# Gate sums ahead of an output projection: four banks, a block half in pieces, another order of sigmoids and weight halves

**Trace summary.** How to read it: one execution, slowest core, us unless ns; L and a number is a source line. 1 busy time by engine, 2 the same in 40 slices (tenths; PEclk the granted TensorE clock), 3 DMA queues, 4 the chain that set the end, 5 groups by cost and what they waited for, 6 DMA issues and landing times. The chain is left out here.

```text
span 2786.6 us, 36177 instructions
## 1 busy us (share of the span) xinstructions
PE 2652.3 (95%) x14103; PEld 2328.7 (84%) x14103; DVE 1429.4 (51%) x2272; ACT 983.9 (35%) x1816; POOL 109.0 (4%) x225
## 2 busy tenths in 40 slices
PE   7998797999899999999799999999999999999998
PEld 7887565888789888788699999999978888888887
DVE  5873463432311365466676666677644444544444
ACT  4231123332322344344355546565531112211211
POOL 0003001000000001000000000000000000000001
PEclk9999899999999999999899999999999999999999
DMA  5444987354452556578853653474473333633232
GB/s 167 128 139 123 260 189 235 110 179 161 146 163 81 187 160 205 176 288 322 287 170 122 216 193 121 138 256 148 140 231 91 97 100 91 211 95 98 82 81 68
DMA packets 371572, 449.48 MB, mean 161 GB/s; under 512 B 83789, under 2 KB 311437, under 8 KB 369036
## 3 DMA queue, kind: packets, MB, share of 16 engines
q1 hardware_dynamic: 343388, 409.12, 46.3%
q0 software_dynamic: 9152, 29.40, 3.3%
q10 hardware_dynamic: 18864, 8.65, 1.1%
HBM read 295.16 MB, written 151.94 MB: 160 GB/s over the span
## 5 line engine op out<-in xcount | busy, mean ns | idle before, releaser
L2935 DVE TENSOR_TENSOR s_xs<-s_xs,s_ps_acc 128x1024 f32<-128x1024 f32 x136 | 165.9, 1221 | 388.4 <-PE s_ps_acc L83 388.4
L81 PE MATMUL banks<-s_ops,s_w 128*128 128x384 f32 (+1 forms) x960 | 314.2, 327 | 13.1 <-DVE s_part L2646 8.0
L82 PE MATMUL banks<-s_ops,s_w 128*128 128x384 f32 (+1 forms) x960 | 313.5, 327 | 0.0
L83 PE MATMUL banks<-s_ops,s_w 128*128 128x384 f32 (+1 forms) x960 | 313.4, 326 | 0.0
L81 PE MATMUL s_ps_acc<-s_w,s_a_halves 128*128 128x512 f32 x728 | 283.2, 389 | 0.0
L82 PE MATMUL s_ps_acc<-s_w,s_a_halves 128*128 128x512 f32 x728 | 283.2, 389 | 0.0
L83 PE MATMUL s_ps_acc<-s_w,s_a_halves 128*128 128x512 f32 x728 | 283.2, 389 | 0.0
L81 PEld LDWEIGHTS banks<-s_ops,s_w 128*128 128x128 f32 x960 | 180.9, 188 | 14.9 <-issue 11.5
L82 PEld LDWEIGHTS banks<-s_ops,s_w 128*128 128x128 f32 x960 | 180.9, 188 | 0.0
L83 PEld LDWEIGHTS banks<-s_ops,s_w 128*128 128x128 f32 x960 | 180.8, 188 | 0.0
L82 PEld LDWEIGHTS s_ps_acc<-s_w,s_a_halves 128*128 128x128 f32 x728 | 136.6, 188 | 28.4
(11 more groups left out here) (410 smaller groups left out, 5980.6 us busy)
## 6 DMA issues: line engine op xcount, KB each, us to landing
ahead_up_raw<-in_w_up_dram SPq DMA_DIRECT2D x96, 512.0 KB, 4.9
ahead_down_raw<-in_w_down_dram SPq DMA_DIRECT2D x64, 512.0 KB, 3.7
scr_h<-s_hs SPq DMA_DIRECT2D x16, 1792.0 KB, 7.3
scr_a<-s_c SPq DMA_DIRECT2D x32, 768.0 KB, 4.1
s_a<-scr_a SPq DMA_DIRECT2D x48, 512.0 KB, 5.0
s_x<-in_x_prompt_dram SPq DMA_DIRECT2D x32, 512.0 KB, 4.8
s_ops<-scr_h SPq DMA_DIRECT2D x20, 768.0 KB, 10.4
scr_a<-s_c SPq DMA_DIRECT2D x16, 640.0 KB, 3.3
```

Source lines behind the costliest of these rows:

```text
L81: nc.tensor.matmul(out, w_hi, x_hi, start=first, stop=False, skip_group_check=onto)
L82: nc.tensor.matmul(out, w_hi, x_lo, start=False, stop=False, skip_group_check=onto)
L83: return nc.tensor.matmul(out, w_lo, x_hi, start=False, stop=last, skip_group_check=onto)
L2935: nc.vector.tensor_tensor(xs[:, slot], xs[:, slot], acc[:, u.bank(e)].rearrange("p a n -> p (a n)"), ALU.add).then_inc(sum_ok, 1)
```

**Timings so far.**

- median of three runs: 2789.63 us (2786.01 to 2796.53)
- profiled execution, its own time: 2788.73 us
- its span in the profile: 2786.6 us
- mean granted TensorE clock: 0.977
- PE busy: 2652.3 us (95%)
- PEld busy: 2328.7 us (84%)
- DVE busy: 1429.4 us (51%)
- ACT busy: 983.9 us (35%)
- POOL busy: 109.0 us (4%)

**Reference program.**

```python
def s5_mixer(u, ...):
    ...
    y = jax.nn.gelu(y.reshape(B, S, D_SSM))
    y = y * jax.nn.sigmoid(y @ w_glu.astype(f32) + b_glu.astype(f32))
    ...

def layer(x, ...):
    h = rmsnorm(x, g_mix)
    z = h @ w_in
    y_pool, new_hist = pool_mixer(z[..., :D_POOL], pool_hist, pos0, w_pool, pool_scale)
    y_ssm, hr, hi = s5_mixer(z[..., D_POOL:], h0_re, h0_im, a_re, a_im, b_re, b_im,
                             c_re, c_im, d_skip, log_dt, w_glu, b_glu)
    x = x + jnp.concatenate([y_pool, y_ssm], axis=-1) @ w_out
    x = x + cross_attn(rmsnorm(x, g_xattn), mk, mv, w_q, w_o)
    hm = rmsnorm(x, g_mlp)
    x = x + jnp.square(jax.nn.relu(hm @ w_up)) @ w_down
    return x, new_hist, hr, hi
```

**Modification.**

- ScalarE and VectorE split block 0 into its halves in four pieces (one per `k`), and TensorE's first gate sum waits for them one by one.
- The first twelve gate sums take turns in four banks: the two gate banks and the two of `acc[:, 1]`. Sums 4 to 11 wait for the sigmoid of sum n - 4, and projection tile 1, the first to write `acc[:, 1]`, waits until all twelve sigmoids are done.
- The sigmoids of blocks 0 to 2, and VectorE's multiplications with them, come in pairs that stand between the halves of `w_out`, of `v` and of the sources of tiles 0 and 1.
- In the stage ahead of it, VectorE instead of ScalarE copies the turned columns out of PSUM, behind its last subtraction.

```diff
--- before.py
+++ after.py
@@ -1044,9 +1044,6 @@
                 nc.scalar.activation(between.glu[:, 0], glu_raw, ACT.Copy).then_inc(between.glu_hi, 1)
                 for i in range(4):
                     scaled(7, i)
-                act.wait_ge(tail_tr, 1)
-                nc.scalar.activation(tails[:], inj_ps[0:STREAMS * HIST, 0], ACT.Copy).then_inc(tail_ok, 1)
-                nc.scalar.activation(tailp[:], inj_ps[0:HIST, 1], ACT.Copy).then_inc(tail_ok, 1)
                 act.dma_start(scr["c"][STEP, :, 0:4].rearrange("p m n -> p (m n)"), pst_own[:].rearrange("p m j b -> p (m j b)")).then_inc(pool_st, 16)
                 memory_pass(3)
 
@@ -1145,6 +1142,9 @@
                 windows(7)
                 dve.wait_ge(between.glu_hi, 1)
                 nc.vector.tensor_tensor(between.glu[:, 1], glu_raw, between.glu[:, 0].bitcast(F32), ALU.subtract).then_inc(between.glu_lo, 1)
+                dve.wait_ge(tail_tr, 1)
+                nc.vector.tensor_copy(tails[:], inj_ps[0:STREAMS * HIST, 0]).then_inc(tail_ok, 1)
+                nc.vector.tensor_copy(tailp[:], inj_ps[0:HIST, 1]).then_inc(tail_ok, 1)
 
             @block.tensor
             def _(pe):
@@ -1315,6 +1315,18 @@
         x_st, ht_st = [sem(f"x_st{i}") for i in range(2)], [sem(f"ht_st{i}") for i in range(2)]
         xp, xs = io["x_prompt"][0].rearrange("(c j) d -> j c d", j=STEP), io["x_sample"].rearrange("b j d -> j b d")
 
+        AHEAD = 12
+
+        def gate_bank(n):
+
+            return acc[:, 1, n % 4 - 2, 0:WB] if n < AHEAD and n % 4 >= 2 else glu_ps[:, n % 2, 0:WB]
+
+        def drained(n):
+
+            return n - 3 if n < AHEAD else n - 1
+
+        halves = lambda i: 4 + i if i else 4
+
         with nc.Block() as block:
 
             @block.sync
@@ -1400,15 +1412,24 @@
                     act.wait_ge(v_in[i % VR], 16 * (i // VR + 1))
                     if i >= 2:
                         act.wait_ge(glu_mm, 4 * (i - 1))
-                    nc.scalar.activation(g_hi[:, i % 2], v[:, i % VR], ACT.Copy).then_inc(ghi_ok, 1)
-
-                def gates(i):
-                    for m in range(4):
+                    if i:
+                        nc.scalar.activation(g_hi[:, i % 2], v[:, i % VR], ACT.Copy).then_inc(ghi_ok, 1)
+                    else:
+                        for k in range(4):
+                            nc.scalar.activation(g_hi[:, 0, k], v[:, 0, k], ACT.Copy).then_inc(ghi_ok, 1)
+
+                def gates(i, ms=range(4)):
+                    for m in ms:
                         n = 4 * i + m
                         act.wait_ge(glu_mm, n + 1)
                         if i:
                             act.wait_ge(out_ok, n - 3)
-                        nc.scalar.activation(gate[:, m], glu_ps[:, n % 2, 0:WB], ACT.Sigmoid, bias=bias[:, m:m + 1]).then_inc(gate_ok, 1)
+                        nc.scalar.activation(gate[:, m], gate_bank(n), ACT.Sigmoid, bias=bias[:, m:m + 1]).then_inc(gate_ok, 1)
+
+                def weight_halves(ks):
+                    for k in ks:
+                        act.wait_ge(raw_in[k], 16)
+                        nc.scalar.activation(w_hi[:, k], raw[:, k], ACT.Copy).then_inc(whi_ok, 1)
 
                 def source_halves(t):
                     act.wait_ge(c_in[t % 2], 16 * (t // 2 + 1))
@@ -1438,18 +1459,20 @@
                 block_half(0)
                 block_half(1)
                 act.wait_ge(bias_in, 16)
-                for k in range(4):
-                    act.wait_ge(raw_in[k], 16)
-                    nc.scalar.activation(w_hi[:, k], raw[:, k], ACT.Copy).then_inc(whi_ok, 1)
-                gates(0)
+                weight_halves((0, 1))
+                gates(0, (0, 1))
+                weight_halves((2,))
+                gates(0, (2, 3))
                 block_half(2)
-                for k in range(4, KD):
-                    act.wait_ge(raw_in[k], 16)
-                    nc.scalar.activation(w_hi[:, k], raw[:, k], ACT.Copy).then_inc(whi_ok, 1)
-                gates(1)
+                weight_halves((3,))
+                gates(1, (0, 1))
+                weight_halves((4, 5))
+                gates(1, (2, 3))
+                weight_halves((6, 7))
                 source_halves(0)
+                gates(2, (0, 1))
                 source_halves(1)
-                gates(2)
+                gates(2, (2, 3))
                 block_half(3)
                 for t in range(TILES):
                     if t % 2 and t // 2 + 3 < NB:
@@ -1466,14 +1489,21 @@
             @block.vector
             def _(dve):
                 def block_half(i):
-                    dve.wait_ge(ghi_ok, i + 1)
-                    nc.vector.tensor_tensor(g_lo[:, i % 2], v[:, i % VR], g_hi[:, i % 2].bitcast(F32), ALU.subtract).then_inc(glo_ok, 1)
-
-                def gated(i):
-                    for m in range(4):
+                    if i:
+                        dve.wait_ge(ghi_ok, halves(i))
+                        nc.vector.tensor_tensor(g_lo[:, i % 2], v[:, i % VR], g_hi[:, i % 2].bitcast(F32), ALU.subtract).then_inc(glo_ok, 1)
+                    else:
+                        for k in range(4):
+                            dve.wait_ge(ghi_ok, k + 1)
+                            nc.vector.tensor_tensor(g_lo[:, 0, k], v[:, 0, k], g_hi[:, 0, k].bitcast(F32), ALU.subtract).then_inc(glo_ok, 1)
+
+                def gated(i, ms=range(4)):
+                    for m in ms:
                         n = 4 * i + m
                         dve.wait_ge(gate_ok, n + 1)
                         nc.vector.tensor_tensor(v[:, i % VR, m], v[:, i % VR, m], gate[:, m], ALU.mult).then_inc(out_ok, 1)
+                    if ms[-1] < 3:
+                        return
                     dve.wait_ge(out_ok, 4 * (i + 1))
                     src = v[:, i % VR].rearrange("p m (j c) -> p m j c", j=2)[:, :, :, CH:NC]
                     nc.vector.tensor_copy(outs[:, :, 2 * i:2 * i + 2], src).then_inc(outs_ok, 1)
@@ -1507,14 +1537,20 @@
 
                 block_half(0)
                 block_half(1)
-                weights(range(4))
-                gated(0)
+                weights((0, 1))
+                gated(0, (0, 1))
+                weights((2,))
+                gated(0, (2, 3))
                 block_half(2)
-                weights(range(4, KD))
-                gated(1)
+                weights((3,))
+                gated(1, (0, 1))
+                weights((4, 5))
+                gated(1, (2, 3))
+                weights((6, 7))
                 source_halves(0)
+                gated(2, (0, 1))
                 source_halves(1)
-                gated(2)
+                gated(2, (2, 3))
                 block_half(3)
                 for t in range(TILES):
                     if t % 2 and t // 2 + 3 < NB:
@@ -1529,14 +1565,17 @@
             @block.tensor
             def _(pe):
                 def gate_products(i):
-                    pe.wait_ge(glo_ok, i + 1)
+                    if i:
+                        pe.wait_ge(glo_ok, halves(i))
                     for m in range(4):
                         n = 4 * i + m
-                        if n >= 2:
-                            pe.wait_ge(gate_ok, n - 1)
+                        if n >= 4:
+                            pe.wait_ge(gate_ok, drained(n))
                         for k in range(4):
+                            if n == 0:
+                                pe.wait_ge(glo_ok, k + 1)
                             cols = slice(m * P, (m + 1) * P)
-                            ins = product3(nc, glu_ps[:, n % 2, 0:WB], glu_hi[:, k, cols], glu_lo[:, k, cols], g_hi[:, i % 2, k], g_lo[:, i % 2, k],
+                            ins = product3(nc, gate_bank(n), glu_hi[:, k, cols], glu_lo[:, k, cols], g_hi[:, i % 2, k], g_lo[:, i % 2, k],
                                            k == 0, k == 3)
                         ins.then_inc(glu_mm, 1)
 
@@ -1544,6 +1583,8 @@
                     pe.wait_ge(slo_ok, 2 * t + 2)
                     if t >= 2:
                         pe.wait_ge(x_ok, 2 * t - 2)
+                    if t == 1:
+                        pe.wait_ge(gate_ok, AHEAD)
                     for k in range(KD):
                         if k == 4 and t % 2 and t // 2 + 3 < NB:
                             gate_products(t // 2 + 3)
```

**Predicted.** TensorE, busy 95% of the span, was taken to bound the kernel, without gaps once the output projection runs. 1.9 + 1.6 + 6.6 + 4.3 - 1.0 - 1.2 = 12.2 us gave about 2777.5 us, range 2770 to 2785.

**Effect.** Run time stayed within half a per cent, down by 0.36%.

The changed kernel takes 2780.16 us (median of six runs, 2778.95 to 2781.85) against 2789.03 us for the kernel before, timed beside it. The ratio is 0.9964 with a 95% interval of 0.9952 to 0.9975: faster by 0.36%, 8.9 us by the medians. A second timing of the same two kernels gave 2781.35 against 2791.80 us, a ratio of 0.9959 (0.9946 to 0.9971). The profiled execution took 2781.23 us, its span is 2779.4 us, and its mean granted clock 0.978.

What follows compares the result with a forecast made beforehand.

Steps and rivals of the forecast that it cites:

- stage entry sooner: Start of the gate stage: VectorE's copies let the store of tailp land sooner, stage near 476.6 instead of 478.55, 1.9 us.
- first product closer to it: First gate sum: splitting block 0 in pipelined quarters brings TensorE's first product about 1.6 us closer to the stage's start.
- waits for sigmoids, less new waits: Early gate sums: 6.6 us of TensorE's waits for sigmoids behind four weight halves go, less 1.0 and 1.2 us new.
- clock: 144 early matmuls: 24.3 us without waits against 18 at full clock; two slow stretches go, one stays, about 4.3 us.
- New waits: TensorE's early gate sums: 1 us for the first sigmoid, 1.2 us ahead of the projection for later source halves.
- The entry's own terms: Entry to the gate stage: 1.9 us from an earlier start, 1.6 us from the first product following it sooner.
- The step least borne out: From the projection's start to the end: full TensorE hands the whole 12.2 us on, about 2777.5 us.
- The danger named: Ahead of the projection: delayed source halves and weights stop TensorE, back to 1.2 GHz, about 2804 us; slower 0.02.

**Why the prediction was right, and where its terms were off.**

The prediction gave 2777.5 us with a range of 2770 to 2785, a gain of about 12 us just within half a per cent. Measured were 2780.16 and, in a second timing, 2781.35 us: 8.9 and 10.5 us faster than the kernel before, inside the range and within half a per cent. That a forecast of 12.2 us came so near is in part luck, as said below.

**The main cause was named rightly.** The gain comes from removing the 6.6 us that TensorE waited for sigmoids, which stood on ScalarE behind runs of four weight halves, and the stretches at 1.2 GHz that followed these waits (from 490 to 494 us 19 matmuls ran before the change and 35 after it). With the four banks and the new order alone, and the old entry to the stage, the kernel took 2781.64 us, 8.9 us less than before, all of the 6.6 us were gone, and the projection started 11.2 us sooner. With the earlier entry alone (block 0 in four pieces, VectorE's copies) it took 2789.68 against 2790.57 us, a ratio of 1.0004 (0.9993 to 1.0014).

**The prediction did not see that banks and order stand in for each other.** With the new order alone the waits fell to 1.2 us and the time by 7.8 us; with the four banks alone, in the old order, to 0.9 us and by 10.1 us. Counted in each trace from VectorE's last sum of windows, in the stage ahead, the order brings the first sigmoid from 28.2 to 26.0 us; the banks leave it late, at 29.3 us, and give TensorE two more sums to compute until then. Together they start the projection 11.2 us sooner, apart 7.8 and 8.5 us.

**The terms up to the projection's start add up to the forecast 12.2 us, but with errors that cancel, which is luck.** In the second trace they come to 50.84 - 39.26 = 11.6 us. Taken from VectorE's last sum of windows, which starts at 460.93 us in one trace and 461.61 us in the other:

| term | forecast | traces |
|---|---|---|
| stage entry sooner | 1.9 | 478.55 - 478.49 + 0.68 = 0.7 |
| first product closer to it | 1.6 | (481.13 - 478.55) - (479.59 - 478.49) = 1.5 |
| waits for sigmoids, less new waits | 6.6 - 1.0 - 1.2 = 4.4 | 6.6 |
| clock | 4.3 | (511.77 - 481.13 - 6.6) - (500.26 - 479.59) = 3.4 |
| sum | 12.2 | 12.2 |

- *Stage entry, 1.9 us forecast, 0.7 measured.* The forecast was that the store of `tailp` (the last columns of the pooling history) moves ahead and ScalarE's last issue of a transfer becomes the bound, at its old time. The store's issue did move, from 12.6 to 9.4 us behind VectorE's last sum of windows. But ScalarE's last issue ends 15.5 instead of 14.6 us behind that sum (477.08 and 475.48 us in the two traces), as its issue of the store ahead, of `pst_own`, now takes 2.91 us (in the kernel before 1.89 us, the row below), and the stage starts 1.4 us behind that last issue where the forecast allowed 1.1. In all four traces with VectorE's copies that issue took 2.58 to 2.91 us, in the four others 1.78 to 2.10 us.

```profile
471.42 1.89 ACTq L1050 DMA_DIRECT2D scr_c<-s_pst_own  x1
```

- *New waits, 2.2 us forecast, 0.0 and 0.6 us in the two traces of the changed kernel.* The first of them was to be a wait for the first sigmoid; this one ends 1.1 and 0.5 us before TensorE comes to need its bank for the fifth sum. The second was to be a wait for source halves ahead of the projection, and this bound is real: the projection starts within 0.1 us of the end of these halves in both traces, 38.6 and 39.2 us behind VectorE's last sum of windows, and in the kernel with banks and order alone, 39.6 us. The wait is short because TensorE comes late itself.
- *Clock, 4.3 us forecast, 3.4 measured.* The forecast took 24.3 us for the 144 early matmuls of the kernel before without their waits, where the trace has 511.77 - 481.13 - 6.6 = 24.0 us, and it counted the slow stretch that stays as long as before. It had 13 matmuls at half clock before, and 23 and 24 in the two traces of the changed kernel. At 0.227 us against 0.125 us each, ten more cost 1.0 us. In the four traces with the old entry the stretch had 13, 14, 24 and 25 slow matmuls, in the four with the new one 23 or 24, so the 13 were a short case; whether the new entry itself makes the stretch long is not shown. The Trainium skill, in "TensorE: Matmul & The Clock Gate", under "What's actually happening", calls the number of cold matmuls run-variable for the same kernel. The one kernel traced twice here had 23 and 24; the spread of 13 to 25 is over seven kernels.
- *What the errors cost.* Since source halves bound the projection's start, a shorter slow stretch or an earlier first matmul would have found them not ready: by these traces an estimate of next to nothing more was to be had. The entry's own terms, 1.9 + 1.6 us in the forecast, brought the first gate matmul 2.1 and 2.2 us sooner than with banks and order alone, and the projection 1.0 and 0.4 us.

**The step least borne out is the last: that TensorE, full behind the projection's start, hands the whole gain on to the end.** The medians give 8.9 and 10.5 us of the 12.2, and the two spans 7.2 us. The intervals of the two timings, 7.0 to 13.4 and 8.1 to 15.1 us, do contain 12.2, so the times alone do not show a loss. The traces show one in the executions that they caught: from the projection's start to the end the two of the changed kernel need 2279.1 and 2279.2 us, the one before 2274.8 us. The forecast took TensorE to have no gaps once the projection runs. That holds within the sums of the projection, but from its start to the end of the kernel before TensorE waits 55.7 us in 22 waits.

In the first trace of the changed kernel, 2.4 us of the 4.3 went at the start of the last stage: TensorE came to a load-bound wait at full clock, idled 4.23 instead of 2.80 us, and restarted at 1.2 GHz. In the second that wait was 2.8 us. In both, 0.9 us went at the last eight transposes of the projection's stage, which took 1.97 us behind a wait of 3.29 us, and 1.09 us behind the same wait in the six other traces. The rest, 1.0 and 3.5 us, is not traced to a place.

Holding the projection of the changed kernel back by 96 matmuls of 0.125 us, 12.0 us, cost 10.0 us by the medians (2791.32 against 2781.35 us). So most of a shift arrives at the end. That a fixed part is lost by the change itself is not shown: with banks and order alone, 11.2 us sooner at the projection, the rest took 2275.4 us, nearly as before.

**The danger named did not come.** It was that sigmoids between the weight halves delay source halves and weights, so that TensorE stops ahead of the projection, falls back to 1.2 GHz and ends near 2804 us. ScalarE and VectorE have next to no idle time between 490 and 494 us (4.00 and 3.97 of 4.00 us busy), and the source halves do set the projection's start. But TensorE stopped at most 0.6 us ahead of the projection, and its clock stayed at 1.00 there.

**What to carry to other kernels.**

When an engine waits for a drain that stands behind other work in a queue, two cures do the same job: move the drain ahead in the queue, or give the waiting engine more banks. Here they made the kernel 7.8 and 10.1 us faster alone, and 8.9 to 10.5 us together with an earlier start, so cost them as alternatives and not as a sum. A start brought forward ahead of such a wait is worth little while the wait stands: with the earlier entry alone, 2.4 us sooner at the first matmul gave 0.6 us at the projection and no time that could be measured. Nor was it worth much once the wait was gone: 2.1 and 2.2 us sooner gave 1.0 and 0.4 us, and in all three traces the projection started within 0.1 us of the end of the halves that VectorE makes for it: these were the next bound. So look for the next bound before adding terms up.

**What the runs showed of the hardware.**

- ScalarE's issue of one 256 KB store took 1.78 to 2.10 us in four traces where SyncE issued its stores of the pooling history after that issue had begun, and 2.58 to 2.91 us in four where SyncE had issued them right ahead of it (469.97 to 471.57 us against 472.01 us in the changed kernel). Why is not shown.
- SyncE's wait for the 30 KB store of `tailp` stayed at 2.8 to 3.1 us, whether it was issued at 471.00 or 473.49 us.
- The granted clock of TensorE held at 1.00 across waits of 0.87 and 0.88 us between gate sums, and stood at 0.50 behind one of 3.83 us. Behind a wait of 2.80 us in the last stage it was 1.00, behind one of 4.23 us it was 0.50.
- The length of a wait did not decide the clock behind it. At the same instruction, behind the same wait of 3.29 us, eight transposes took 1.09 us in six traces and 1.97 us in the two of the changed kernel; at the entry of the last stage, behind 3.58 to 3.59 us, the first matmul took 0.47 us in two traces and 0.76 to 0.77 us in six.
